# Pacing the weight loads of a decoder layer by what has already landed

## The chip, the cores and the metric

The kernel runs on the 8 cores of one Trainium2 chip, each of which works on its own part and talks to no other. The metric is the device time of one execution in microseconds, that of the slowest core. A profile shows one execution; its span runs from a core's first instruction to its last.

## The reference

One decoder layer with 256 tokens and a width of 2048, in float32. The input x is normalized and multiplied by one wide projection `w_in`; from its columns two attention mixers take their queries, keys, values and gates. One (NSA) attends to compressed blocks, selected blocks and a window; the other (DSA) picks 64 keys per query by an indexer. Then

```
y = sigmoid(mg_nsa) * (o_nsa @ w_up_nsa) + sigmoid(mg_dsa) * (o_dsa @ w_up_dsa)
x = x + y @ w_out
x = x + (p @ w_ple_proj) * sigmoid(rms(x, ple_norm_g) @ w_ple_gate)
```

The weights are far larger than everything else, and each core reads some 140 MB of them once.

## The kernel before

A core owns 64 of the 256 tokens and half of the 2048 output columns. TensorE multiplies the core's few tokens by a long stream of weights, and each weight is used once. The stream is cut into chunks of 1 MB (128 partitions with 2048 float32 each) and is held in `ring`, a buffer of 14 such slots (`RING`). The blocks of the stream, in order, are in `BLOCKS`: `small`, `iq`, `nq`, ... `mg3` of the wide projection, `c1` and `c2` of the compression, `un0` to `ud1`, `out0`, `out1`, `ple`, and last the gate weights in two parts, `ga` (8 loads of 768 KB) and `gb` (3 of 512 KB and 2 of 256 KB).

`LOADS` lists the transfers as (first chunk, number of chunks). Most of them bring two chunks at once, 2 MB; the first two, the last one of `out1` and `ple` bring one. In all there are 80 loads of weights, and SyncE's queue (SP) issues them in this order, after two loads of x. Each is split over the core's 16 DMA engines and adds 16 to the semaphore `landed` of its slot when it is complete, one for each engine. `LANDING` says for each chunk which semaphore and which count mean that it is there.

TensorE's program runs through the blocks in the order of the stream. `own` handles most blocks: it waits for a chunk's landing (`chunk`), multiplies, and adds one to `chunk_used` behind the last matmul of the chunk. The four key blocks (`kc`, `ks`, `dk`, `kw`) go through `every`, where ScalarE and VectorE first split the weights into a high and a low part (`high_parts`, `low_parts`). The attention steps are put between the chunks of `mg1` to `mg3`.

SP has nothing else to do: before a load into a slot that was used before, it waits at L296 until `chunk_used` shows that slot as free, and it issues the load at once (its instructions stand under L299). After the last load it waits for the results and issues three of the four stores.

Of the kernel before, what the change touches and what calls it, by code (L numbers as in the profile page):

```python
# [25 lines left out]
P = 128  # L26
# [34 lines left out]
CHUNK = 4 * N  # L61
# [5 lines left out]
START, END = {}, {}  # L67
# [5 lines left out]
RING = 14  # L73
PAIRED = range(2, N_COMMON + 16, 2)
LOADS = [(c, 2 if c in PAIRED else 1) for c in range(N_CHUNKS) if c - 1 not in PAIRED]


def _landings():

    count, of = [0] * RING, {}  # L80
    for first, n in LOADS:
        count[first % RING] += 1
        for c in range(first, first + n):
            of[c] = (first % RING, 16 * count[first % RING])
    return of


LANDING = _landings()

GATES = {"ga": (slice(0, 384), (2,) * 8), "gb": (slice(384, N), (4, 4, 4, 2, 2))}  # L90


KEY_BLOCKS = ("kc", "ks", "dk", "kw")
# [23 lines left out]
def build(nc, x_t, vec_d, p_t, w2_d, w_small, w_stream, w_gate, w_ple, out):  # L117
# [5 lines left out]
    def sem(name):  # L123
        return ctx.enter_context(nc.semaphore(name))

    with ctx:
# [120 lines left out]
        landed = [sem(f"landed{s}") for s in range(RING)]  # L247
# [23 lines left out]
        def bank_of(name, t=0):  # L271
            return (TURN[name] + t) % NACC
# [6 lines left out]
        at = 0  # L279
        for name, (cols, kts) in GATES.items():  # L280
            for i, n in enumerate(kts):
# [7 lines left out]
        @block.sync  # L289
        def _(sp):  # L290
            for c in range(2):
                sp.dma_start(hT[:, 8 * c:8 * c + 8, :], x_t[c].rearrange("p (k t) -> p k t", t=T)).then_inc(x_in[c], 16)
            for c, n in LOADS:
                if c + n > RING:

                    sp.wait_ge(chunk_used, c + n - RING)  # L296
                src, slot = sources[c], c % RING
                dst = ring[:, slot:slot + 2, :].rearrange("p c n -> p (c n)") if n == 2 else ring[:, slot, 0:src.shape[-1]]
                sp.dma_start(dst, src).then_inc(landed[slot], 16)  # L299

            for n, name, half in ((0, "ga", 0), (0, "ga", 1), (1, "gb", 0)):
                cols = GATES[name][0]
                sp.wait_ge(out_ready, n + 1)
                sp.dma_start(out[:, half * N + cols.start:half * N + cols.stop],
                             g_t[half * OWN:(half + 1) * OWN, cols]).then_inc(stored, 16)
            sp.wait_ge(stored, 64)
# [88 lines left out]
        def _(act):  # L395
# [177 lines left out]
            act.wait_ge(ss2_step, 4)  # L573
            for name, (cols, _) in GATES.items():
                act.wait_ge(chunk_used, END[name])
                s.activation(g_t[:, cols], acc[bank_of(name)][:, 0:cols.stop - cols.start], ACT.Tanh, scale=half_rstd[:, 0:1]).then_inc(g_tanh, 1)
            act.wait_ge(out_ready, 2)
            cols = GATES["gb"][0]
            act.dma_start(out[:, N + cols.start:N + cols.stop], g_t[OWN:P, cols]).then_inc(stored, 16)
# [3 lines left out]
        def _(dve):  # L583
# [266 lines left out]
            dve.wait_ge(acc_out[bank_of("ple")], TURN["ple"] // NACC + 1)  # L850
            for n, (cols, _) in enumerate(GATES.values()):
                dve.wait_ge(g_tanh, n + 1)
                v.scalar_tensor_tensor(out=g_t[:, cols], in0=g_t[:, cols], scalar=1.0, in1=ple[:, cols], op0=ALU.add,
                                       op1=ALU.mult).then_inc(g_step, 1)
                dve.wait_ge(g_step, n + 1)
                v.tensor_tensor(g_t[:, cols], g_t[:, cols], x2[:, 0, cols], ALU.add).then_inc(out_ready, 1)
# [3 lines left out]
        def _(pe):  # L860
# [20 lines left out]
            def own(name, src, kts, hook=None, per=None, width=N):  # L881

                o, kt = acc_free(name), 0
                for i, n in enumerate(per or (2,) * (kts // 2)):
                    w = chunk(START[name] + i)
                    for k in range(n):
                        for half in range(2):
                            e = mm.matmul(o[half * OWN:(half + 1) * OWN, 0:width], src[:, kt, :],  # L888
                                          w[:, (2 * k + half) * width:(2 * k + half + 1) * width], start=(kt == 0),
                                          stop=(kt == kts - 1))  # L890
                        kt += 1
                    e.then_inc(chunk_used, 1)
                    if hook:
                        hook(i)
# [264 lines left out]
            for name, hook in (("ga", during_gate), ("gb", None)):  # L1159
                cols, kts = GATES[name]  # L1160
                own(name, x2T, KD, hook, kts, cols.stop - cols.start)
# [95 lines left out]
```

## Time and profile before

| | us |
|---|---|
| median of 3 runs | 445.58 (445.23 to 446.58) |
| the profiled execution, its time | 445.37 |
| its span, slowest core (core 6) | 443.6 |
| spans of the other cores | 440.8 to 442.7 |
| TensorE busy on core 6 | 386.9 (87%) |
| bytes moved by DMA on core 6 | 147.55 MB, mean 333 GB/s |

The profiled execution's time lies 1.8 us above its span; these are what the device does ahead of the first instruction and behind the last. The profile's DMA share is the mean busy share of a core's 16 DMA engines: 1.00 means that all of them were busy through the stretch, 0.50 that they were busy half of it on average.

### The profile page before, as it was taken

How to read it: one execution, taken by the hardware profiler on the slowest of the kernel's cores; microseconds unless marked ns; L12 is line 12 of the kernel's file. 1: busy time of each engine (PE TensorE's matmuls, PEld its weight loads, DVE VectorE, ACT ScalarE, POOL GpSimd, SP SyncE). 2: the span in 40 equal slices, each digit the busy share in tenths (PEclk: the TensorE clock that was granted, in tenths of full speed). 3: DMA queues.
4: the chain of work that ended last, by engine and by line, in shares of the span. 5: the costliest groups of instructions: out<-in, count | busy, mean ns of one | idle time of the engine just before them, and what ended most of it. 6: DMA issues, size and time to landing. Idle time of an engine off the chain costs nothing.

```text
span 443.6 us, 4620 instructions; the slowest of 8 cores (440.8 to 443.6 us)
## 1 busy us (share of the span) xinstructions
PE 386.9 (87%) x1965; PEld 195.8 (44%) x1965; DVE 112.2 (25%) x231; ACT 87.3 (20%) x151; POOL 20.7 (5%) x49
## 2 busy tenths in 40 slices
PE   0699999969999999999999999999985758766966
PEld 0694332228843885238735854344421213222323
DVE  3915104724204221025214411331300101010101
ACT  3704011024123112123215213321200000000000
POOL 3001001000006001001010010000000000000010
PEclk9999888877888888888999999999999999899899
DMA  8999999999999999999999999999999999999993
GB/s 247 338 332 338 340 331 344 344 350 344 340 340 337 343 337 344 346 341 344 346 334 347 337 341 340 338 343 344 338 343 344 343 350 344 340 343 334 340 324 114
DMA packets 12581, 147.55 MB, mean 333 GB/s; under 512 B 1552, under 2 KB 1936, under 8 KB 3856
## 3 DMA queue, kind: packets, MB, share of 16 engines
q1 hardware_dynamic: 12048, 146.84, 97.2%
q10 hardware_dynamic: 512, 0.42, 0.3%
q8 instruction: 15, 0.25, 0.2%
q14 instruction: 6, 0.05, 0.0%
HBM read 146.99 MB, written 0.26 MB: 332 GB/s over the span
## 4 chain that ended last, share of the span: by engine, by line
PE 54%; DMA 32%; DVE 6%; issue 4%; ACT 3%; POOL 0%; DVEq 0%; ACTq 0%
DMA ring<-in_w_stream 25%; PE acc L888 22%; PE acc L907 8%; PE acc L909 7%; PE acc L908 7%; DMA ring<-in_w_gate 5%; PE acc L943 2%; PE acc L923 2%; PE aux_s L1060 2%; DMA vec<-in_vec 2%; ACT prob L543 1%; DVE x_own L604 1%; DVE w_lo L723 1%; ACT w_hi L426 1%; PE aux_t L958 1%
## 5 line engine op out<-in xcount | busy, mean ns | idle before, releaser
L888 PE MATMUL acc<-ring,h_own 128*64 128x512 f32 x576 | 146.1, 653 | 3.2 <-DMA ring<-in_w_stream 3.2
L888 PEld LDWEIGHTS acc<-ring,h_own 128*64 128x64 f32 x576 | 40.6, 146 | 85.7 <-issue 78.2
L907 PE MATMUL acc<-w_hi,hT_hi 128*128 128x512 f32 x128 | 54.3, 424 | 2.5 <-DVE w_lo L723 2.5
L723 DVE TENSOR_TENSOR w_lo<-ring,w_hi 128x2048 fp32r<-128x2048 f32 x16 | 37.6, 2348 | 74.6 <-ACT w_hi L426 74.6
L909 PE MATMUL acc<-w_lo,hT_hi 128*128 128x512 f32 x128 | 53.7, 420 | 0.0
L908 PE MATMUL acc<-w_hi,hT_lo 128*128 128x512 f32 x128 | 53.6, 418 | 0.0
L888 PE MATMUL acc<-ring,yT 128*64 128x512 f32 x128 | 32.8, 657 | 13.1 <-DMA ring<-in_w_stream 13.1
L888 PE MATMUL acc<-ring,oT 128*64 128x512 f32 x128 | 31.0, 626 | 13.4 <-DMA ring<-in_w_stream 13.4
L426 ACT ACTIVATE w_hi<-ring 128x2048 fp32r<-128x2048 f32 x16 | 30.6, 1912 | 52.9 <-PE acc L909 33.3
L907 PEld LDWEIGHTS acc<-w_hi,hT_hi 128*128 128x128 f32 x128 | 26.6, 208 | 11.8 <-issue 6.4
L908 PEld LDWEIGHTS acc<-w_hi,hT_lo 128*128 128x128 f32 x128 | 26.7, 209 | 5.4
L909 PEld LDWEIGHTS acc<-w_lo,hT_hi 128*128 128x128 f32 x128 | 26.5, 207 | 5.6
L943 PE MATMUL acc<-ring,hT 128*128 128x64 f32 x64 | 14.2, 423 | 15.1 <-DMA ring<-in_w_small 14.5
L888 PEld LDWEIGHTS acc<-ring,yT 128*64 128x64 f32 x128 | 9.3, 148 | 33.8 <-DMA ring<-in_w_stream 17.4
L888 PEld LDWEIGHTS acc<-ring,oT 128*64 128x64 f32 x128 | 8.8, 143 | 34.7 <-DMA ring<-in_w_stream 19.6
L943 PEld LDWEIGHTS acc<-ring,hT 128*128 128x128 f32 x64 | 13.8, 332 | 15.3 <-DMA ring<-in_w_small 14.5
L888 PE MATMUL acc<-ring,x2T 128*64 128x384 f32 (+1 forms) x128 | 16.2, 387 | 4.9 <-DMA ring<-in_w_gate 4.6
L819 DVE SCALAR_TENSOR_TENSOR mg_t<-mg_t,acc 128x512 f32<-128x512 f32 x4 | 2.8, 688 | 44.4 <-PE acc L888 44.4
L888 PEld LDWEIGHTS acc<-ring,x2T 128*64 128x64 f32 x128 | 7.5, 136 | 12.9 <-DMA ring<-in_w_gate 7.1
L404 ACT ACTIVATE yT<-aux_t 128x512 f32<-128x512 f32 x2 | 1.2, 597 | 50.0 <-PE aux_t L932 50.0
L830 DVE TENSOR_SCALAR x<-acc 128x512 f32<-128x512 f32 x2 | 1.4, 692 | 37.9 <-PE acc L888 37.9
L371 POOL TENSOR_TENSOR xf<-kvT,vec 128x240 f32<-128x240 f32 x8 | 7.5, 971 | 55.5 <-ACT kvT L404 55.5
(192 smaller groups left out, 245.9 us busy)
## 6 DMA issues: line engine op xcount, KB each, us to landing
ring<-in_w_stream SPq DMA_DIRECT2D x63, 2048.0 KB, 31.3
ring<-in_w_gate SPq DMA_DIRECT2D x8, 768.0 KB, 34.6
hT<-in_x_t SPq DMA_DIRECT2D x2, 1024.0 KB, 8.3
ring<-in_w_stream SPq DMA_DIRECT2D x2, 1024.0 KB, 26.9
ring<-in_w_gate SPq DMA_DIRECT2D x3, 512.0 KB, 24.6
ring<-in_w_ple SPq DMA_DIRECT2D x1, 1024.0 KB, 38.2
ring<-in_w_small SPq DMA_DIRECT2D x1, 832.0 KB, 12.8
ring<-in_w_gate SPq DMA_DIRECT2D x2, 256.0 KB, 22.9
```

What stands on the lines that cost most here:

```text
L371: g.tensor_tensor(xf[:, kv, l0:l0 + CSTR, grp * NC:(grp + 1) * NC], view[:, :, half:half + NC], vec[:, at:at + CSTR].unsqueeze(2).to_broad ...
L426: s.activation(w_hi[:, i % HI, :], ring[:, c % RING, :], ACT.Copy).then_inc(w_rounded, 1)
L543: s.activation(prob[:, br, :], prob[:, br, :], ACT.Exp, bias=neg_mx[:, br:br + 1], accum_out=rowsum[:, br + 1 if br < 2 else 3:br + 2 if b ...
L604: v.scalar_tensor_tensor(out=x_own[:, kts, :], in0=src, scalar=one, in1=x_own[:, kts, :], op0=ALU.mult, op1=ALU.add).then_inc(x_picked if ...
L723: v.tensor_tensor(w_lo[slot][:, :], ring[:, slot, :], w_hi[:, i % HI, :].bitcast(F32), ALU.subtract).then_inc(w_split, 1)
L888: e = mm.matmul(o[half * OWN:(half + 1) * OWN, 0:width], src[:, kt, :], w[:, (2 * k + half) * width:(2 * k + half + 1) * width], start=(kt ...
L907: mm.matmul(o[t][:, :], high, w_hi[:, i % HI, cols], start=(kt == 0), stop=False)
L908: mm.matmul(o[t][:, :], low, w_hi[:, i % HI, cols], start=False, stop=False)
L909: e = mm.matmul(o[t][:, :], high, w_lo[slot][:, cols], start=False, stop=(kt == KD - 1))
L923: e = mm.matmul(o[tile * NBP:(tile + 1) * NBP, 0:HID], xf[:, kv, pos, :], w[:, k * HID:(k + 1) * HID], start=(pos < 4), stop=(pos >= CLEN ...
L943: mm.matmul(o[:, t * ID:(t + 1) * ID], hT[:, kt, t * P:(t + 1) * P], w[:, kt * SMALL:kt * SMALL + ID], start=(kt == 0), stop=(kt == KD - 1))
L1060: e = mm.matmul(aux[b][half * OWN:(half + 1) * OWN, out_cols], stationary[:, half * OWN:(half + 1) * OWN], moving[half], start=starts[0], ...
```

## The change

Every load from the one with chunk 10 on (`FREE`) gets a second wait. SP now also waits until a certain earlier load has landed on all 16 engines. `_paced` finds that load by counting bytes backwards from the new one: the loads just before it that together hold at most 2 MB (`AHEAD`) may still be under way, and the one before those must have landed. `_load_bytes` gives the bytes of a load. The wait for a free slot stays, ahead of the new one. Nothing else is changed: the same loads go to the same slots in the same order.

```diff
+AHEAD = 2 * 2 ** 20
+
+
+def _load_bytes(first, n):
+
+    for name, (cols, kts) in GATES.items():
+        if START[name] <= first < END[name]:
+            return kts[first - START[name]] * 2 * (cols.stop - cols.start) * P * 4
+    return n * CHUNK * P * 4
+
+
+def _paced():
+
+    behind, paced = [], {}
+    for first, n in LOADS:
+        left = AHEAD
+        for earlier, m in reversed(behind):
+            left -= _load_bytes(earlier, m)
+            if left < 0:
+                paced[first] = earlier
+                break
+        behind.append((first, n))
+    return {c: e for c, e in paced.items() if c >= FREE}
+
+
+FREE = 10
+PACED = _paced()
...
                     sp.wait_ge(chunk_used, c + n - RING)
+                if c in PACED:
+
+                    sp.wait_ge(landed[PACED[c] % RING], LANDING[PACED[c]][1])
                 src, slot = sources[c], c % RING
```

## Rows read from the trace of the kernel before

**Rows 1.** The page of core 6: span, and DMA in 40 slices of the span.

```profile
span 443.6 us, 4620 instructions; the slowest of 8 cores (440.8 to 443.6 us)
...
DMA  8999999999999999999999999999999999999993
GB/s 247 338 332 338 340 331 344 344 350 344 340 340 337 343 337 344 346 341 344 346 334 347 337 341 340 338 343 344 338 343 344 343 350 344 340 343 334 340 324 114
```

**Rows 2.** Core 6, chain that ended last, from 400 us: start, us, what.

```profile
369.73 39.72 DMA ring<-in_w_stream
...
409.49 4.26 PE acc L888 x11
413.74 24.23 DMA ring<-in_w_gate
...
438.02 1.99 PE acc L888 x32
```

**Rows 3.** Core 6, what SP waited for from 60 to 444 us: total, times, longest.

```profile
SPq L299 <- PE acc L888: 233.3, 51, 8.2
SPq L299 <- PE acc L909: 84.5, 8, 14.0
```

**Rows 4.** Core 6, `ring` from 60 to 444 us: time from issue to landing.

```profile
DMA to landing us min/median/max: 17.3/31.3/39.8
```

**Rows 5.** Core 6 by stretches of time: engines' busy us, TensorE's granted clock, DMA share, GB/s.

```profile
0.00:1.70 1.70, 0.00 (x0) 0.00 (x0) 0.49 (x14) 0.00 (x0) 1.13 (x11) 1.00 0.00 0
...
2.80:4.00 1.20, 0.00 (x0) 0.00 (x0) 0.00 (x0) 0.00 (x0) 0.77 (x4) 1.00 1.01 396
60.00:409.00 349.00, 316.41 (x1569) 157.44 (x1565) 83.62 (x158) 66.94 (x114) 14.63 (x22) 0.91 1.00 342
...
430.00:432.00 2.00, 1.30 (x8) 0.29 (x4) 0.00 (x0) 0.00 (x0) 0.00 (x0) 1.00 0.99 330
432.00:434.00 2.00, 1.55 (x10) 0.53 (x10) 0.00 (x0) 0.00 (x0) 0.00 (x0) 1.00 0.82 290
434.00:435.00 1.00, 1.00 (x8) 0.44 (x8) 0.00 (x0) 0.00 (x0) 0.00 (x0) 1.00 0.56 223
435.00:436.00 1.00, 0.89 (x12) 0.45 (x10) 0.00 (x0) 0.43 (x1) 0.00 (x0) 1.00 0.39 156
436.00:437.00 1.00, 0.89 (x17) 0.65 (x14) 0.71 (x2) 0.15 (x1) 0.00 (x0) 1.00 0.23 90
437.00:438.00 1.00, 0.88 (x16) 0.63 (x12) 0.41 (x1) 0.00 (x0) 0.00 (x0) 1.00 0.16 64
```

**Rows 6.** Core 7, the stretch that answers to the last six of rows 5.

```profile
430.00:437.00 7.00, 5.21 (x48) 2.71 (x48) 1.11 (x2) 0.58 (x1) 0.00 (x0) 1.00 0.87 286
```

**Rows 7.** Core 7, chain that ended last.

```profile
412.37 24.71 DMA ring<-in_w_gate
```

**Rows 8.** Spans and granted clocks of the cores.

```profile
core 3: 442.7 us, clock 0.918
core 4: 442.7 us, clock 0.915
...
core 6: 443.6 us, clock 0.918
core 7: 442.6 us, clock 0.916
```

**Rows 9.** Core 6, DMA issues: kind, count, KB each, us to landing.

```profile
ring<-in_w_gate SPq DMA_DIRECT2D x8, 768.0 KB, 34.6
...
out_cols<-g_t SPq DMA_DIRECT2D x2, 96.0 KB, 2.2
...
out_cols<-g_t SPq DMA_DIRECT2D x1, 32.0 KB, 1.8
```

**Rows 10.** Core 6, SP from 0 to 60 us: start, us, what.

```profile
0.73 0.86 SPq L292 DMA_DIRECT2D hT<-in_x_t  x2
```

**Rows 11.** Core 6, TensorE's last run of matmuls, with the wait ahead of it.

```profile
433.96 6.03 PE L888 MATMUL acc<-ring,x2T 128*64 128x384 f32 x72 [0.29 <-DMA ring<-in_w_gate]
```

**Rows 12.** Core 6, what TensorE waited for from 320 to 444 us.

```profile
PE acc L888 <- DMA ring<-in_w_stream: 26.5, 14, 2.8
PE acc L888 <- DMA ring<-in_w_gate: 4.6, 5, 1.3
```

## The prediction

> **What bounds the kernel.** I read the page's slices first, then the chain of waits, then the waits of SP and TensorE, and last the stretches at both ends. The slices show the 16 DMA engines of core 6 full from the first slice to the last but one [rows 1]; from 60 to 409 us their share is 1.00 at 342 GB/s [rows 5]. So the time is the bytes over that rate, plus what both ends cost. The chain's last two long pieces are loads, from their issue to their landing [rows 2], and from 320 us on TensorE waits only for weights, 31.1 us in all [rows 12]. In the middle TensorE is behind the stream, but that costs the DMA engines nothing: SP waits for free slots most of the time [rows 3], and a load lands no sooner than 17.3 us after its issue, 31.3 us at the median [rows 4]. As a 2 MB load is 2.10 MB / 342 = 6.1 us of transfer, some three to six loads always lie queued. No engine ever lacks work before the end.
>
> The ends are another matter. From 430 us the share falls step by step, 0.99, 0.82, 0.56, 0.39, 0.23, 0.16 [rows 5]. With 16 engines, 0.56 is 9 busy ones and 0.16 is two or three. A load counts as landed only when the last engine has brought its part, so the two slowest engines set the end and the others have nothing left. The first engines run dry soon after 431 us. The third-last load lands at 413.74 + 24.23 = 437.97 us [rows 2]; two loads with 0.52 MB follow, 33 KB for each engine, 1.3 us at the 25 GB/s below, so the last one lands at 439.3 us. The engines are spread over 7 to 8 us. How the spread grew does not show in these views, as full engines look alike; I take it that it was built up along the stream.
>
> How fast is one engine? In the full stretch 342 / 16 = 21.4 GB/s. With fewer busy it is more: 223 / (0.56 x 16) = 24.9, 156 / (0.39 x 16) = 25.0, 64 / (0.16 x 16) = 25.0; at the start, where all 16 are busy, 396 / 16.2 = 24.5 [rows 5]. So an engine can do 25, and in the stream something shared holds it at 21.4. An idle engine's part goes to those that work.
>
> **What the change does, part by part.** It removes, adds and moves no bytes. It moves 74 of the 80 issues of weights later (the first six, up to chunk 9, are free).
>
> (1) The new wait. For 2 MB loads the rule comes out as: issue a load when the last but one has landed on all engines. The slowest engine then still has the whole previous load, 6.1 us at 21.4 GB/s, or 131 KB / 25 = 5.2 us at best. How long does an issue take to reach the engines? The first issue is at 0.73 us [rows 10], and up to 1.70 us the share is 0.00 [rows 5]: at least 1.0 us. At most it is a whole small transfer, 1.8 to 2.2 us from issue to landing [rows 9]. Both are well under 5.2 us, so the engine that sets the landings never runs dry. Cost on it: 0. If that cover were gone, each us of lateness on each of the 59 paced 2 MB loads would be a us of time.
>
> (2) What is queued behind the wait on SP: the later loads, in an order that each of them needs anyway, and the stores. The last weight load is now held until the fifth-last has landed, at about 433.9 us, where TensorE's last run of matmuls starts on its arrival [rows 11]; the three loads between hold 1.5 MB, 3.9 us or more on the slowest engine, against 1.0 to 2.2. Cost 0. The first store can only follow the results, 3 us later still. TensorE, and ScalarE in the key blocks, wait for landings; these come no later by (1).
>
> (3) Slots. A load waits for its slot as well. Issue now falls at the free slot, and the shortest flight is 17.3 us [rows 4], which is 5 us more than the 2 x 6.1 us that the new wait leaves; so slots are free before the wait is over. Cost 0.
>
> (4) The fast engines. One that is further ahead of the slowest than 6.1 us less the issue's way runs dry: 6.1 - 2.2 to 6.1 - 1.0, a cap of 3.9 to 5.1 us on the spread. In the gate stage the rule leaves two loads of 768 KB, 1.57 MB / 342 = 4.6 us, and the cap is 2.4 to 3.6 us; I take 3.0, the middle of the two bounds. Idle, these engines give their share of the rate to those behind, which gain up to 25 / 21.4, 0.17 us for each us. To go from 7 or 8 us down to 3 takes some 27 us at that pace; the paced stream is 380 us long.
>
> (5) What that is worth at the end. Core 6 moves 660 + 580 + 223 + 156 + 90 + 64 = 1773 KB from 430 to 438 us [rows 5] and some 50 KB more; at 342 GB/s these take 5.3 us, and the last landing would be 435.3 instead of 439.3. So the uneven end costs 4.0 us, about half the spread. Core 7 moves 7 x 286 = 2002 KB to 437 us [rows 6], an estimated 130 more to its last landing at 412.37 + 24.71 + 1.3 = 438.4 [rows 7]; they take 6.2 us, so 436.2, an uneven end of 2.2 us. With a spread of 3.0 us the end costs half of that, 1.5 us. Core 6 would have its last weights at 436.8 and core 7 at 437.7. Core 7 is then the slowest, 439.3 - 437.7 = 1.6 us sooner than core 6 now. Cores 3 and 4 end 0.9 us before core 6 today [rows 8] and have the same kind of end; they don't take over. If the freed rate also evens out cores 6 and 7, both land at (435.3 + 436.2) / 2 + 1.5 = 437.25, a gain of 2.05. No row shows this evening out, so I take 1.6. Bounds: cap 3.6, no evening out: tail 1.8, gain 1.3; cap 2.4 with it: tail 1.2, gain 2.35. Behind the last landing nothing changes (4.3 us to the span's end).
>
> **Sum.** 0 + 0 + 0 - 1.6 us. The profiled execution took 445.37 us (span 443.6, 1.8 around it), so 443.8; it lies 0.2 under the median of 445.58, from which the forecast is 444.0 us, -0.36%. What a measurement of this kernel can tell is about 0.3%, 1.3 us, so this is just beyond it.
>
> A rule of the Trainium skill speaks against the change. DMA: Bandwidth & Descriptors, Rules for kernel authors, says to issue a DMA early and wait late, so that its fixed cost overlaps; its section on the anatomy of one DMA puts that cost at about 2.0 us. If it were exposed once on each of 74 paced loads the kernel would be some 148 us slower, by an estimate from that page. Here the small stores' 1.8 to 2.2 us agree with the size; whether it is exposed is the last rival's question.
>
> **Rivals.**
>
> Nothing to measure (444.4 to 446.2). The caps bite little, as the spread may be built up late, or the freed rate goes to the 16 engines of another core rather than to the slow ones of the same core. For it: core 7 has a small uneven end already, and once it is the slowest, only 2.2 us are to be had. Against: 4.0 us of core 6. Gain 0 to 1.2.
>
> Even engines (442.4 to 443.2). The cap keeps all engines abreast to the end, restarting ones losing a further bit of their lead. Then the end costs almost nothing and core 7 lands at 436.2: 439.3 - 436.2 = 3.1, down to 442.5. Against: a fast engine may still lead by one load less the way of the issue.
>
> Refill too late (slower). The place is the wait for the last of 16 engines: if one engine has a long pause, the other 15 run dry together, and the rate is lost, not passed on. It decides where the share falls below 342 / (16 x 25) = 0.85, as above that the busy engines can make up for the idle. At 0.84 the rate is 336 GB/s, and the 380 us of paced stream grow by 1.8%, 6 to 7 us: 451. For it: a load's queue shrinks from 31 us to some 12, and the issue's way is a third of one load. Against: 5.2 us of cover on the slowest engine, and a median engine that is only half the spread ahead.
>
> **Chances.** Forecast (443.2 to 444.4) 0.43; nothing 0.28; even engines 0.14; refill too late 0.15. The range from 442.5 to 446.0 takes in the first three, and leaves out the last. The forecast's own range is 443.2 to 444.4. Faster by over 0.3% (under 444.24): most of the forecast and all of the even engines, 0.50; within 0.3%: 0.35; slower 0.15.
>
> **What would show it.** In the profile after, SP waits for landings of `ring` and no longer for TensorE. A 2 MB load lands about 12 us after its issue, a 768 KB one about 7. From 60 to 409 us the rate stays at 341 to 343 GB/s, with a share of 0.95 to 1.00. The fall of the share at the end takes 3 us rather than 7, and rates fall later but steeper. TensorE's 31 us of waits behind 320 us shrink by 1 to 3. I am wrong if the rate in the full stretch moves by 1 GB/s or more (1.1 us over 380), if the spread at the end stays, or if slots come free after the new wait.

## The result, and the profile after

The changed kernel is slower. Its median over 6 runs is 451.48 us (450.32 to 454.22), against 445.48 us (445.23 to 446.58) for 6 runs of the kernel before beside it; the ratio is 1.0143 [1.012, 1.0165]. The forecast was 444.0 us with a range up to 446.0. The profiled execution of the changed kernel took 450.93 us; its span is 449.1 us. In the changed file SP's new wait is L328, its issue of loads L331, its stores L336, and `own` has its matmuls at L920.

The page of the slowest core, now core 0 (answers to [rows 1]), with the page's rows of loads behind it (kind, count, KB each, median us from issue to landing; [rows 9] has the 768 KB loads of before):

```profile
span 449.1 us, 4692 instructions; the slowest of 8 cores (441.6 to 449.1 us)
...
DMA  7999999999999999999999999999999999998996
GB/s 212 343 337 335 330 346 331 339 346 339 330 339 341 334 328 331 340 337 344 340 341 337 345 339 331 342 325 336 343 328 346 339 346 328 349 337 292 284 326 206
...
ring<-in_w_stream SPq DMA_DIRECT2D x63, 2048.0 KB, 12.5
ring<-in_w_gate SPq DMA_DIRECT2D x8, 768.0 KB, 7.5
...
ring<-in_w_ple SPq DMA_DIRECT2D x1, 1024.0 KB, 7.7
```

The engines are as busy as before, a 9 in every slice, and yet they move less: slices of 325 to 331 GB/s stand among those of 340. New are two slices near the end, 292 and 284, where before had 334 and 340. The flights are those that the rule asks for: 12.5 us for 2 MB and 7.5 us for 768 KB.

What SP waited for on core 0 from 60 to 450 us (total us, times, longest), which answers to [rows 3]:

```profile
SPq L328 <- DMA ring<-in_w_stream: 333.7, 58, 6.9
...
SPq L331 <- PE acc L920: 0.5, 2, 0.3
```

TensorE's free slots no longer hold SP up; the landings do. The flight of `ring` loads on core 0 from 60 to 400 us, against 17.3/31.3/39.8 in [rows 4]:

```profile
DMA to landing us min/median/max: 11.0/12.5/13.3
```

Core 0 by stretches (us of length; five engines' busy us; TensorE's granted clock; DMA share; GB/s), which answers to [rows 5]:

```profile
60.00:409.00 349.00, 319.72 (x1577) 158.07 (x1575) 82.93 (x158) 67.64 (x115) 14.62 (x22) 0.90 1.00 338
...
411.00:412.00 1.00, 0.50 (x4) 0.22 (x6) 0.00 (x0) 0.00 (x0) 0.00 (x0) 1.00 0.83 336
412.00:413.00 1.00, 1.00 (x8) 0.41 (x6) 0.00 (x0) 0.00 (x0) 0.00 (x0) 1.00 0.41 172
413.00:414.00 1.00, 1.00 (x8) 0.29 (x4) 0.00 (x0) 0.00 (x0) 0.00 (x0) 1.00 0.57 115
414.00:415.00 1.00, 1.00 (x8) 0.30 (x6) 0.00 (x0) 0.00 (x0) 0.00 (x0) 1.00 0.76 287
...
442.00:444.00 2.00, 1.61 (x26) 1.31 (x26) 0.21 (x1) 0.00 (x0) 0.00 (x0) 1.00 0.99 376
444.00:445.00 1.00, 1.00 (x22) 0.99 (x20) 0.00 (x0) 0.00 (x0) 0.00 (x0) 1.00 0.56 169
```

Three things are to be seen. The full stretch has a share of 1.00, as before, at 338 GB/s; from 60 to 400 us the mean of the eight cores' rows is 340.4 GB/s, where the kernel before has 342.75. At 412 to 415 us there is a hole in which the share falls to 0.41; on the same core before, the share of that stretch is full, at 346 GB/s. And the end is now a cliff: 0.99, 0.56, nothing. The staircase of 0.82, 0.56, 0.39, 0.23, 0.16 is gone. So the change did to the end what it was forecast to do, and the kernel lost more elsewhere.

The hole's place is in the chain of core 0 (start us, us, what):

```profile
398.80 12.66 DMA ring<-in_w_stream
...
411.52 0.33 SPq L331
...
411.94 10.38 DMA ring<-in_w_gate
```

The load of 2 MB issued at 398.80 lands at 411.46. Only then may `ple` be issued (411.52). What is still under way is the last chunk of `out1`, 1 MB, 3 us of transfer.

The spans of the cores:

```profile
core 0: 449.1 us, clock 0.916
core 1: 447.3 us, clock 0.912
...
core 6: 444.9 us, clock 0.913
core 7: 441.6 us, clock 0.916
```

Before, the eight lay within 440.8 to 443.6 us; now they lie within 441.6 to 449.1.

**Where the 5.5 us of span went.** The trace has the moment at which each of the 16 engines adds its one to `landed`. The *spread* of a load is the last of the 16 less the first; what the end loses to it is the last less the mean, called *uneven end* here. In the table the stream and the tail are taken between means of the 16 landings, so that the evenness stands in a row of its own. It has means over the eight cores of each profiled execution, in us.

| | before | after | difference |
|---|---|---|---|
| last 2 MB load landed, mean of its 16 engines | 404.1 | 406.8 | +2.7 |
| from there to the last load, mean of its 16 engines | 30.9 | 33.3 | +2.4 |
| uneven end in the last landing | 2.91 | 0.73 | -2.2 |
| mean span | 442.2 | 445.1 | +2.9 |
| slowest core less the mean | 1.4 | 4.0 | +2.6 |

The stream lost 2.7 us and the tail 2.4 us; evenness gave 2.2 us back, and 2.6 us came from the cores drifting apart. By the last of the 16 engines alone the stream looks better than it is, 407.4 and 408.6 us, as that moment holds most of the gain in evenness already. The drift varies: over the 6 runs the slowest core less the mean is 4.0, 4.8, 2.1, 3.9, 2.7 and 2.7 us, 3.3 at the median. Over 11 other runs of the kernel before it is 0.6 to 1.8 us, 1.3 at the median (those beside e6 and e9 below).

The spread itself: in the kernel before it grows from 2.7 us (20 to 60 us) over 4.4 (140 to 180) to about 6 (340 to 400); in the changed kernel it stays at 2.5 to 2.8 us throughout.

### The profile page after: what moved, and what is told of

It is laid out like the page before. It is cut to its first block, busy times and chain, and to the rows that moved or that the text cites. A ratio compares the mean times of both kernels' runs of the same rounds, so it can differ in the third digit from the quotient of the medians.

```text
span 449.1 us, 4692 instructions; the slowest of 8 cores (441.6 to 449.1 us)
## 1 busy us (share of the span) xinstructions
PE 388.2 (86%) x1965; PEld 195.3 (43%) x1965; DVE 111.5 (25%) x231; ACT 87.2 (19%) x151; POOL 20.7 (5%) x49
## 4 chain that ended last, share of the span: by engine, by line
PE 49%; DMA 39%; DVE 6%; issue 3%; ACT 3%; POOL 0%; SPq 0%; DVEq 0%; ACTq 0%
DMA ring<-in_w_stream 30%; PE acc L920 19%; PE acc L939 7%; PE acc L941 7%; PE acc L940 7%; DMA ring<-in_w_gate 7%; PE acc L975 2%; PE acc L955 2%; DMA vec<-in_vec 2%; DVE x_own L636 1%; ACT prob L575 1%; DVE w_lo L755 1%; ACT w_hi L458 1%; PE aux_t L990 1%; DVE sq_sum L645 1%
## 5 line engine op out<-in xcount | busy, mean ns | idle before, releaser
L920 PE MATMUL acc<-ring,h_own 128*64 128x512 f32 x576 | 146.3, 656 | 2.0 <-DMA ring<-in_w_stream 2.0
L920 PEld LDWEIGHTS acc<-ring,h_own 128*64 128x64 f32 x576 | 41.1, 147 | 84.2 <-issue 79.5
L920 PE MATMUL acc<-ring,oT 128*64 128x512 f32 x128 | 33.0, 656 | 14.3 <-DMA ring<-in_w_stream 14.3
L920 PE MATMUL acc<-ring,yT 128*64 128x512 f32 x128 | 32.1, 648 | 11.9 <-DMA ring<-in_w_stream 11.8
L939 PEld LDWEIGHTS acc<-w_hi,hT_hi 128*128 128x128 f32 x128 | 26.3, 205 | 12.5 <-issue 6.4
L920 PEld LDWEIGHTS acc<-ring,oT 128*64 128x64 f32 x128 | 9.0, 147 | 36.7 <-DMA ring<-in_w_stream 21.8
L920 PEld LDWEIGHTS acc<-ring,yT 128*64 128x64 f32 x128 | 9.2, 148 | 32.0 <-issue 16.8
L920 PE MATMUL acc<-ring,x2T 128*64 128x384 f32 (+1 forms) x128 | 16.2, 387 | 7.1 <-DMA ring<-in_w_gate 6.9
L920 PEld LDWEIGHTS acc<-ring,x2T 128*64 128x64 f32 x128 | 7.5, 136 | 15.4 <-DMA ring<-in_w_gate 7.9
## 6 DMA issues: line engine op xcount, KB each, us to landing
ring<-in_w_stream SPq DMA_DIRECT2D x63, 2048.0 KB, 12.5
ring<-in_w_stream SPq DMA_DIRECT2D x2, 1024.0 KB, 12.5
```

Source lines behind the costliest of these rows:

```text
L939: mm.matmul(o[t][:, :], high, w_hi[:, i % HI, cols], start=(kt == 0), stop=False)
```

## The experiments

The medians of the kernel before differ by chip, 444.7 to 445.5 us on some and about 454 on others, so only ratios to the kernel before on the same chip are compared. "Free" means without the new wait, "paced" with it.

### Which part costs: the stream, the tail, or the load of ple

Four kernels ran together. Against the changed kernel:

```diff
-AHEAD = 2 * 2 ** 20
+AHEAD = 4 * 2 ** 20                                                       # e1_ahead4
-PACED = _paced()
+PACED = {c: e for c, e in _paced().items() if c < START["ple"] - 1}       # e2_stream_only
+PACED = {c: e for c, e in _paced().items() if c >= START["ple"] - 1}      # e3_tail_only
+PACED = {c: e for c, e in _paced().items() if c != START["ple"]}          # e4_ple_free
```

> Loads under way may be 4 MB instead of 2 MB. Theory A (in the changed kernel the 16 DMA engines run in step, and in step their packets take longer: 342 GB/s before against 338 to 340 with every engine busy): with 4 MB the cap on the spread is some 10 us and does not bite, so the rate from 60 to 409 us is back at 342 GB/s, no hole stands at the 1 MB loads, and the time is 445.0 to 446.0 us. Rival B (a short queue as such costs rate, whatever the spread): the load's flight is some 18 us, still well short of 31, the rate stays at 340 to 341 and the time is 447 us or more.

> Only the 2 MB loads are paced, by 2 MB; the last load of out1, ple and the gate loads are issued as soon as their slot is free. Theory A (in step is slower) puts some 2.4 us of the loss into the stream and theory C (at the 1 MB and 768 KB loads what is left under way is shorter than an issue's way to the engines) puts some 2.4 us and more into what follows. With both: the rate from 60 to 360 us is 339 to 341 GB/s, the hole at ple is gone, and the time is 447 to 449 us. If only C is at work: 444 to 445.5 us, as the engines enter the last part with a spread of 2.5 us.

> Only the loads from the last one of out1 on are paced (the last of out1, ple, 13 gate loads). Theory A: the stream keeps its 342 GB/s. Theory C: the DMA share falls below 0.9 near the landing of ple and the time is 447 to 449.5 us. If C is wrong and only the stream loses: 444 to 445.5 us, with the uneven end shorter than before.

> As the changed kernel, but the load of ple has no added wait. In the changed kernel it waits for the last 2 MB load while only 1 MB is under way, and the DMA share falls to 0.08 for half a us. Theory C: the hole goes, 1.5 to 2.5 us are won, 449 to 450 us. If the hole is only a symptom (the engines would have waited elsewhere): no change, 451.5 us.

| | ratio to before | rate 60 to 400 us, mean of cores | uneven end, us |
|---|---|---|---|
| e1_ahead4 | 1.0031 [1.0006, 1.0056] | 336.1 | 2.74 |
| e2_stream_only | 1.0103 [1.0067, 1.0139] | 333.0 | 1.75 |
| e3_tail_only | 1.0053 [1.0028, 1.0077] | 336.6 | 0.64 |
| e4_ple_free | 1.0159 [1.0101, 1.0216] | 331.75 | 0.56 |

Core 4 from 60 to 400 us in e2 (paced there) and in e3 (free there), one fence each:

```profile
60.00:400.00 340.00, 313.15 (x1497) 156.68 (x1495) 80.86 (x154) 66.89 (x113) 14.62 (x22) 0.86 1.00 332
```

```profile
60.00:400.00 340.00, 293.39 (x1503) 145.35 (x1503) 80.58 (x154) 66.77 (x113) 12.57 (x22) 0.96 1.00 336
```

Both have a share of 1.00, and the paced one moves 1.2% less. The stream and the tail each cost time, and the two excesses, 1.03% and 0.53%, add up to 1.56%, near the 1.43% of the whole. The sum is closer than it should be: in e3 the engines enter the tail 6.6 us apart, in the changed kernel 2.7 us, and so its hole is larger. With 4 MB under way the rate is nearly that of e3's free stream (336.1 against 336.6), but the spread grows there to 5.7 us and the end is uneven again: nothing is gained by it, and 0.3% is still lost, which lies between the two expectations.

The hole is in the tail. In e3, core 4 from 416 to 420 us, and its neighbour core 5 in the same stretch (each core counts from its own start):

```profile
416.00:418.00 2.00, 1.07 (x4) 0.38 (x6) 0.00 (x0) 0.00 (x0) 0.00 (x0) 0.81 0.33 139
418.00:420.00 2.00, 2.00 (x10) 0.66 (x8) 0.00 (x0) 0.00 (x0) 0.00 (x0) 0.81 0.30 94
```

```profile
416.00:418.00 2.00, 2.00 (x10) 0.65 (x8) 0.00 (x0) 0.00 (x0) 0.00 (x0) 0.81 0.91 291
418.00:420.00 2.00, 2.00 (x10) 0.65 (x8) 0.00 (x0) 0.00 (x0) 0.00 (x0) 0.81 0.99 400
```

While core 4 stands mostly idle its neighbour runs at 400 GB/s, well above the 336 of its stream. Core 5 ended at 450.5 us and core 4 at 454.9; cores 0 and 1, and 2 and 3, ended 4 us apart too (447.3 and 451.3, 451.4 and 447.3). In the 10 us that begin 2 us before the last 2 MB load has landed, an engine of core 4 is idle for 2.8 us on average, one of core 5 for 0.8 us. In each of the four pairs of e3 the core with more idle time ended later, and so it is in the four pairs of the changed kernel and in three of e6 (the fourth ended level, within 0.1 us). So what one core loses in the hole, the other of the pair takes, and the time goes by the one that lost. The Trainium skill (HBM Reference, Specifications) says that the two cores of a domain share its bandwidth, about 358 GB/s for each, and that one that streams alone gets about 425; these rows agree in kind, with 400.

In e4 `ple` has no added wait, and the hole is gone (core 4, 418 to 420 and 422 to 424 us):

```profile
418.00:420.00 2.00, 0.32 (x2) 0.00 (x0) 0.00 (x0) 0.00 (x0) 0.00 (x0) 1.00 0.92 315
422.00:424.00 2.00, 2.00 (x6) 0.49 (x4) 0.00 (x0) 0.00 (x0) 0.00 (x0) 0.50 0.98 332
```

Yet its time is no better than that of the whole change: neither the 449 to 450 us nor the 451.5 us of the expectation can be told from it, as its interval is over 1% wide and a gain of some tenths of a percent would not be seen. The traces say more. By means of the 16 engines the tail takes 30.9 and 31.1 us in the two profiles of the kernel before, 33.3 and 33.5 in the two of the changed kernel, and 32.7 in e4, on a slower chip; the idle time of an engine in those 10 us is 1.4 and 1.0 us as a mean of the cores in the two of the changed kernel, and none in e4. So the hole is worth some 0.6 to 1.4 us of the 2.4 that the tail lost, by traces alone and not by the time. What is left must come from the other paced loads of 0.25 to 1 MB; no run isolates them.

### The change and the kernel before on one chip, and a late start

e6 is the changed kernel again, e9 the kernel before again. e7 paces only chunks 114 to 126, so that the spread is free to grow until some 345 us and has to shrink afterwards:

```diff
-PACED = _paced()
+PACED = {c: e for c, e in _paced().items() if START["out0"] + 1 <= c < START["ple"] - 1}
```

> The changed kernel, unaltered, so that its loss and its rates are had on the same chip as those of the next three. Both theories: 1.2 to 1.7% slower than the kernel before, rate in the stream 0.7 to 1.4% lower at a DMA share of 1.00, a hole at the landing of ple.

> Only the last seven 2 MB loads (chunks 114 to 126) are paced; everything before and behind them is issued as in the kernel before. If running in step costs rate only while it lasts, the price is some 1% of 45 us, 0.5 us, and the engines reach the end with a spread of 3 us instead of 6, worth 1 to 1.5 us: 0.1 to 0.3% faster than the kernel before. If a short queue or late issues cost more than that, or the spread has grown back by the end: the same or slower, up to 0.3%.

> The kernel before, unaltered, for its rates by stretches on the same chip as the others. Theory A: from 20 to 60 us, when a load's 16 landings lie within 2 to 3 us of each other though six loads are queued, the rate is some 1% below that from 180 to 400 us, when they lie 5 us or more apart. Rival B: no such difference, as the queue is longest early.

e6: 450.18 against 444.68 us, ratio 1.013 [1.0109, 1.0152]. e7: 446.16 us, 1.0033 [1.0021, 1.0046]. e9, one run: 445.81 us.

Core 4 from 60 to 400 us in e6, and in e9:

```profile
60.00:400.00 340.00, 300.42 (x1539) 149.12 (x1535) 82.39 (x157) 66.81 (x113) 14.65 (x22) 0.95 1.00 340
```

```profile
60.00:400.00 340.00, 312.18 (x1540) 152.62 (x1537) 82.33 (x157) 66.49 (x113) 14.65 (x22) 0.90 1.00 344
```

The mean of the eight cores is 339.25 against 342.75 GB/s, -1.0%. On one chip, then, the loss of rate repeats. It is there in a stretch that has no hole and no gap in the share.

The early part of these traces separates the queue from the engines' step. From 30 to 60 us the engines are as close in the kernel before as in the changed one, a spread of 2.8 to 3.0 us against 2.7 to 2.9, but the queues differ: in the one 6 MB or more are under way at any moment (issued and not yet landed), in the other 2 to 4 MB. Core 4, e6 and then e9:

```profile
30.00:60.00 30.00, 30.00 (x174) 13.45 (x174) 7.96 (x23) 6.76 (x13) 1.50 (x3) 1.00 1.00 333
```

```profile
30.00:60.00 30.00, 30.00 (x174) 13.32 (x172) 7.95 (x23) 6.77 (x13) 1.50 (x3) 1.00 0.99 337
```

Over eight cores the four profiles that are free in this stretch (both of the kernel before, e7, e8) have 337.9 to 339.1 GB/s, the two paced ones 336.4 and 335.75: -0.7%, and more than the scatter of either group. On the chips of e1 to e4 and e10 to e13 the order is the same: 329.4 and 326.5 paced by 2 MB (e2, e4) against 330.0 free (e3), with 331.6 at 4 MB (e1); 328.25 against 333.0 and 330.25 against 331.1 at two other pitches. So the shorter queue costs rate where the spread is the same.

e7 was to win time if evening out the engines costs nothing. From 350 to 395 us core 0 shows (e7, then e9):

```profile
350.00:395.00 45.00, 31.59 (x160) 10.68 (x160) 3.46 (x6) 0.60 (x1) 0.00 (x0) 0.96 1.00 337
```

```profile
350.00:395.00 45.00, 37.58 (x154) 11.87 (x152) 3.46 (x6) 0.60 (x1) 0.00 (x0) 0.77 1.00 346
```

Over eight cores the means are 335.8 and 344.4, -2.5%. 2.5% of 45 us is 1.1 us, and 0.8 to 1.1 us of uneven end was all that it could win back (1.82 in e7, 2.60 in e9, 2.91 in the first profile of the kernel before). It came out 0.33% slower, where 0.1 to 0.3% faster was expected if evenness pays. So the working step of the forecast, that a leader's idle time goes to those behind it, did not hold at its price: the spread shrank, and the sum of the rates fell meanwhile.

### A burst of pacing: does the rate come back at once?

e8 paces only chunks 30 to 50, some 60 us of the stream. If what costs is that few loads are queued, the rate is back as soon as the queue is. If what costs is that the engines are in step, it comes back as the spread grows again.

```diff
-PACED = _paced()
+PACED = {c: e for c, e in _paced().items() if 30 <= c <= 50}
```

> Only the loads of chunks 30 to 50 are paced (about 110 to 175 us), then no more. Theory A (in step is slower): the pacing brings the 16 landings of a load within 2 to 3 us, and as the spread grows back only slowly once the queue is long again, the rate from 180 to 240 us stays below that of the kernel before on the same chip by 0.5% or more, and comes up over the next 100 us. Rival B (a short queue is slower): from 190 us on the queue is as long as before, and so is the rate, within 0.3%.

One run, 447.96 us. Core 0 in the burst and behind it (e8, then e9):

```profile
115.00:175.00 60.00, 55.27 (x339) 33.26 (x339) 11.24 (x7) 13.62 (x16) 8.72 (x10) 0.97 1.00 336
185.00:245.00 60.00, 53.85 (x217) 31.47 (x218) 18.87 (x16) 16.65 (x18) 3.32 (x7) 0.87 1.00 342
```

```profile
115.00:175.00 60.00, 56.98 (x343) 33.42 (x342) 11.51 (x7) 13.63 (x16) 8.69 (x10) 0.97 1.00 344
185.00:245.00 60.00, 56.85 (x255) 35.06 (x256) 21.16 (x17) 18.70 (x20) 3.33 (x7) 1.00 1.00 345
```

Over eight cores: 337.6 against 342.0 in the burst (-1.3%), 342.6 against 343.6 behind it (-0.3%), while the spread there is still 3.3 us and has not yet grown back. Most of the rate came back with the queue, as the rival of the expectation had it. This agrees with the short queue as the cause seen at 30 to 60 us. Of the engines' step it says that a spread of 3.3 us instead of some 5 was worth 0.3% there at most. It is one profile of each kernel.

The trace shows one thing more on this side. In the paced kernels the rate dips 1.25 to 2.25 us after each issue of a 2 MB load (from some 341 to 344 down to 333 to 337 GB/s in the changed kernel and e6, and to 327 in e2), and the kernel before has no such dip (341 to 345). And an engine's last packets of a load, while the next load has not reached it, take 0.91 to 1.12 us each, against 0.79 once it has (about 110 and 957 packets counted). This fits a short queue. It is an observation, and no run isolates it.

### Another pitch of the weights in memory

If engines in step collide in the same parts of memory, the distance between rows of the weights should matter. Before and after have `PITCH = 2 * CHUNK + 384`. Two pitches ran, each free and with the stream alone paced as in e2:

```diff
-PITCH = 2 * CHUNK + 384
+PITCH = 2 * CHUNK            # e10_p0_free, e11_p0_paced
+PITCH = 2 * CHUNK + 896      # e12_p896_free, e13_p896_paced
```

> The kernel before with the rows of the weight stream laid end to end in HBM: a row of 16 KB every 16,384 bytes instead of every 17,920. It is the base for the next kernel. If the cost of running in step comes from where the 16 engines read at the same moment, the row pitch should move the rates: this one 0 to 3% below the kernel before.

> The same row pitch of 16,384 bytes, 2 MB loads paced by 2 MB, the rest free. Addresses decide: the loss of pacing (rate from 60 to 400 us against the kernel with this pitch and free loads) is another than the 1.0 to 1.2% at 17,920 bytes, by half or more in one direction. Rival, the queue or the issue costs: the loss is 0.8 to 1.4% at any pitch.

> The kernel before with a row of the weight stream every 19,968 bytes. Base for the next kernel: within 1% of the kernel before if only large powers of two are bad.

> The same row pitch of 19,968 bytes, 2 MB loads paced by 2 MB, the rest free. Addresses decide: the loss of pacing differs from that at 17,920 bytes by half or more. Rival: it is 0.8 to 1.4% here too.

| | ratio to before | rate 60 to 400 us |
|---|---|---|
| e10_p0_free | 0.9992 [0.9949, 1.0035] | 336.9 |
| e11_p0_paced | 1.012 [1.0034, 1.0207] | 331.9 |
| e12_p896_free | 0.9999 [0.9961, 1.0037] | 335.4 |
| e13_p896_paced | 1.0077 [1.0038, 1.0115] | 333.9 |

The free kernels don't care for the pitch, within 0.4%. Pacing costs 1.5% of the rate with one and 0.45% with the other, against 1.0% for e6. But the intervals of the times overlap widely, and the free profiles e3, e10 and e12 lie 0.45% apart themselves (335.4 to 336.9). It stays open.

### The engines put out of step by hand

The last three have no wait for landings in the stream; they start from the kernel before. e14 loads 0.5 MB more behind the second load, in four loads of 8 rows, so that 8 of the 16 engines get all of it and fall behind. e15 loads the same 0.5 MB in two loads of 16 rows, which all engines share. Nobody reads these bytes. Both hold SP ahead of chunk 12 until they are there, 17 us on core 6, which the kernel before doesn't do.

```diff
+                if c == 12:
+                    sp.wait_ge(skewed, 64)                                 # e15: 32
...
+                if c == 1:
+                    flat = ring[:, 12:14, :].rearrange("p c n -> p (c n)")
+                    for r in range(4):                                     # e15: 2
+                        rows = slice(r * 8, (r + 1) * 8)                   # e15: 16 rows
+                        sp.dma_start(flat[rows, :], w_stream[1, rows, 0:2 * CHUNK]).then_inc(skewed, 16)
```

> The kernel before with four small loads (8 rows of 16 KB each, weights that nobody reads, into ring slots that are loaded later) behind the fourth load. 8 rows go to eight of the 16 engines alone, so these fall some 3 us behind the other eight while the queue is as long as ever. If running in step costs rate whatever the queue, the rate from 20 to 100 us is 1% above that of the next kernel. If only the short queue of the paced kernels costs, both have the same rate within 0.3%.

> The control for the kernel ahead of it: the same 512 KB in two loads of 16 rows, which all 16 engines share, so no engine falls behind. Rate from 20 to 60 us 338 to 339 GB/s at a spread of 2.7 us, as in the kernel before; time 1 to 2 us over the kernel before for the added bytes. If in step costs rate, the kernel ahead of it is 0.5 to 1 us faster than this one; if not, the same or slower, by its larger spread at the end.

e14: 1.0006 [0.9983, 1.0029]; e15: 1.0105 [1.007, 1.014]. Both move the same bytes. From 60 to 100 us, with a spread of 6.0 us in e14 and 3.9 in e15, core 6 shows (e14, then e15):

```profile
60.00:100.00 40.00, 29.25 (x148) 9.26 (x146) 14.27 (x38) 4.77 (x9) 1.43 (x3) 0.96 1.00 338
```

```profile
60.00:100.00 40.00, 29.10 (x146) 9.18 (x142) 14.27 (x38) 4.43 (x8) 1.43 (x3) 0.96 0.99 324
```

The means over the cores are 338 and 333.6 there, 340.6 and 338.4 at 180 to 220 us, 338.8 and 336.9 from 60 to 400 us. Here both have full queues and no added wait in the stream, and the one with the larger spread is faster. But from 20 to 60 us both are low, 327.5 and 326.1 where e3 has 331.3, and e15 is some 3 us slower than its 0.5 MB explains (1.5 us by the rate); I have no reason for either. A control that is slower than it should be makes the comparison weak.

e16 needs no extra bytes: rows 0 to 63 of the second chunk come as eight loads of 8 rows, the rest as one.

```diff
+                if c == 1:
+                    for r in range(0, 64, 8):
+                        sp.dma_start(dst[r:r + 8], src[r:r + 8]).then_inc(skewed, 16)
+                    dst, src = dst[64:P], src[64:P]
...
+                if c == 1:
+                    pe.wait_ge(skewed, 128)
```

> The kernel before, but rows 0 to 63 of the load of chunk 1 go out as eight loads of 8 rows, which eight of the 16 engines carry alone, and rows 64 to 127 as one load. No byte is added, and eight engines are 3 us behind from the start. The kernel with 512 KB of added bytes and this skew was as fast as the kernel before (ratio 1.0006), and these bytes are worth 1.5 us. If the skew is what helps: 0.2 to 0.5% faster than the kernel before. If the gain over the control was chance: within 0.2% or slower, by a more uneven end.

On core 1 eight engines end their part of the second chunk at 16.8 to 18.6 us and the other eight at 21.8 to 24.6, as meant.

e16: 452.86 against 454.12 us, 0.9964 [0.9943, 0.9986]. It is faster than the kernel before, by 1.3 us, inside the 0.2 to 0.5% that was expected if the skew helps. Its spread is 5.4 to 6.9 us throughout, its rate from 60 to 400 us 340.1 GB/s (core 5 below), where the free kernels before it on chips as slow had 335.4 to 336.9; on its own chip the kernel before was timed but has no profile. Its uneven end is 3.96 us; it wins in spite of it.

```profile
60.00:400.00 340.00, 290.04 (x1514) 143.52 (x1514) 80.62 (x155) 67.64 (x115) 12.58 (x22) 0.97 1.00 340
```

### What the runs leave open

In the stream the change does two things at once, a short queue and engines in step. For the queue speak the stretch from 30 to 60 us, -0.7% at the same spread, and e8; for the step only e14 to e16, which also change the first loads, and whose effect could come from there. The rise of the rate along the stream, which e9 was run for, speaks for neither. The kernel before has it, 338.9 GB/s from 20 to 60 us and 344.0 from 340 to 400 (e9), while its spread grows; but the changed kernel has it too, 337.1 to 342.3, and e6, 336.6 to 340.5, with a spread that stays at 2.5 to 2.8 us. So it comes from something else that grows with time. How much of the 1% is left for the step is open: no run has a short queue with a large spread. A kernel that waits for the first engine's part of a load instead of the last one's would have had it; it was not tried.

## Why the prediction was wrong

**Step (1), the wait for landings costs nothing.** For 2 MB loads its mechanism held: the share stays at 1.00 and flights are 12.5 us, as forecast. It was not worked out for a 1 MB load in front. Ahead of `ple` the rule leaves only 1 MB, 3 us, under way. In the hole of core 0 `ple` is issued at 411.52 us and its first packet runs at 413.67: the way of this issue is 2.1 us, near the upper one of the two bounds, and on the losing cores of the other pairs it is 2.5 to 2.6 us, above it. The engines, which were ahead of the slowest by up to the spread of 2.5 to 2.8 us, had been empty from 411.8 us on. The step priced the last three loads and 59 equal ones, and passed over the one seam where the sizes change.

**Step (2), what is queued behind the wait.** The text counts one load too few: the last weight load waits for the sixth-last, and the four loads between hold 1.75 MB, which is more cover and not less. Stores and TensorE were not delayed by the queue itself. TensorE's waits behind 320 us, up to 450 us now, did not shrink by 1 to 3 us as forecast; they grew from 31.1 us on core 6 [rows 12], and 28.6 on core 0, to 35.5 (core 0, total us, times, longest):

```profile
PE acc L920 <- DMA ring<-in_w_stream: 26.1, 13, 3.6
PE acc L920 <- DMA ring<-in_w_gate: 6.9, 10, 1.6
PE acc L920 <- DMA ring<-in_w_ple: 2.5, 1, 2.5
```

**Step (3), slots.** Right: SP waits 0.5 us for TensorE's slots after 60 us, where it was 317.8 us [rows 3].

**Step (4), the spread is capped and the freed rate goes to those behind.** The first half was right, and even modest: the cap was put at 3.9 to 5.1 us in the stream, and the spread is 2.5 to 2.8. The second half failed. It took 342 GB/s as a constant that the 16 engines of a core divide among themselves. The sum of the rates fell instead, to 340.4 (first profile) and 339.25 (e6), -0.7% and -1.0%, and to -2.5% while e7's engines were being drawn together. The term that was put at nothing is the short queue: 0.7% of the rate at an equal spread (30 to 60 us), which over the 380 us of paced stream is 2.7 us, about what the stream lost; e6 lost 1.0% of the rate, and how the rest divides is open. The text itself named 1 GB/s as the point from which it is wrong. A share of 1.00 was read as "nothing is lost"; it says that an engine has a packet in hand, not how fast the packet moves.

**Step (5), an end worth 1.6 us.** The uneven end shrank by 2.2 us on the mean of the cores, 2.91 to 0.73, more than was priced. The tail as a whole grew by 2.4 us besides, part of it by the hole, the rest where its loads are short and few bytes are queued (e3: +0.53%). And the step looked at one core at a time. What core 0 loses in its hole core 1 can take, so the cores drift apart, 0.6 to 1.8 us before and 1.8 to 4.8 in the ten runs of the changed kernel, and the metric is the slowest.

**The sum.** -1.6 us was forecast, 0 for the stream and -1.6 for the end. Measured on spans it is +2.7 stream, +2.4 tail, -2.2 end, +2.6 drift, together 5.5.

**The rivals.** The time of 451.5 us is that of "refill too late" (451), which had a chance of 0.15 and lay outside the range. Its place, the seam of the wait for the last engine, was right for `ple` alone. Its price was worked out from a share below 0.85 for 380 us, and there the share is 1.00; that the numbers agree is chance. "Nothing to measure" gave as a reason that the freed rate may go to the 16 engines of another core; this is what the hole in e3 shows, at a loss and not at nothing. The rule of the Trainium skill to issue early and wait late (DMA: Bandwidth & Descriptors, Rules for kernel authors) pointed the right way. The fixed cost of 2.0 us, which that page fits to DMAs issued by GpSimd where here SP issues, was not exposed on each of 74 loads, which would have been 148 us; it was exposed where a seam left less cover than that.

## What to carry to other kernels

Don't hold a stream of loads back so that its engines end together, unless what the end costs is more than the short queue takes from the stream: evenness was worth 2.2 us here, and 7.7 us were paid for it. Where loads must be paced, work the cover out at each change of load size, against the full way of an issue under load, and for the leading engine, not the slowest. Price a change in a shared rate on all cores at once, as the time is that of the core that loses.

## What the runs showed of the hardware

- A DMA share of 1.00 does not fix the rate. With 2 to 4 MB under way in place of 6 or more a core moved 0.7% less at the same spread (30 to 60 us), and 0.7 to 1.0% less from 60 to 400 us.
- Along the stream the rate rises by 4 to 5 GB/s in the free and in the paced kernel alike (e9 338.9 to 344.0, e6 336.6 to 340.5), whether the spread grows or not. The cause is open.
- Engines that start 5.4 us or more apart and stay so did no harm: e16 was faster than the kernel before (0.9964), by a cause that is not isolated.
- From SP's issue to the first packet it took 1.0 us at the very start [rows 5, 10], and 2.1 to 2.6 us at the seam on the core of each pair that lost more there.
- When one core's engines idle, the other core of its pair speeds up at once, to 400 GB/s in e3, and this shows as cores that end 4 us apart.
- A transfer of 8 rows keeps 8 of the 16 engines busy (e16's second chunk: eight end at 16.8 to 18.6 us, eight at 21.8 to 24.6); four such loads of 128 KB gave a spread of 6.0 us at 60 to 100 us. An early lead is kept for hundreds of us where the queues are long: 6.7 us at 340 to 400 us in e14.
